# The output projection of the second block's attention as seven products over pairs of tiles

## What was changed

The projection leaves `pe_product` and becomes four pairs (p, p + 4) of seven products, with one chunk of weights each. The operand's three sums per quad (a fourth overwrites the second half of a mixed tile) are made on VectorE in `out_sums`, at steps 37, 38, 41 and 45 of the attention's loop; the first two weight sums at steps 42 and 43. The pairs are put together in a buffer of their own, `gate_out`, and `up_w`, and added to `h`. The rows of the weights are reordered so that each quad's tiles are ready in turn.

```diff
-OUT_ROWS = [0, 1, 2, 3, 4, 6, 7, 5]
+OUT_ROWS = [0, 1, 3, 4, 2, 6, 7, 5]
+OUT_SUMS_AT = [-3, -2, 1, 5]
...
+            def out2_operand(product, q):
+                low, high = mixed[OUT_ROWS[q]], mixed[OUT_ROWS[q + 4]]
+                return {"a": low[:, 0:HALF], "e": high[:, 0:HALF], "f": high[:, HALF:S], "d": low[:, HALF:S],
+                        "c": out_t(0, q), "b": out_t(1, q), "g": out_t(2, q)}[product]
...
-                pe.wait_ge(sem("heads_normed"), 2 * layer + 2)
-                pe.wait_ge(sem("mixed"), 8 * layer + 7)
-                pe_product(pe, "out2", lambda k: mixed[OUT_ROWS[k]], layer,
-                           lambda k: (sem("mixed"), 8 * layer + (8 if k == DT - 1 else 7)))
-                wait_evacuated(pe, "out2", DT - 1, layer=layer)
+                for p in range(DOWN_PAIRS):
+                    seven("out2", layer, p, UP_QUADS, out2_operand,
+                          (lambda product, quad: (sem("out_sums"), 4 * layer + quad + 1)) if p == 0 else None,
+                          "aefdcbg" if p == 0 else "aebdgcf", by_quads=p == 0)
                 ffn("b", 3 * layer + 2, layer)
...
-                    wait_evacuated(act, "out2", 2 * p, layer=layer)
-                    wait_evacuated(act, "out2", 2 * p + 1, layer=layer)
+                    take_first(SEVEN_AT["out2", layer, p])
+                    act.wait_ge(sem("h_mixed"), 8 * layer + 2 * p + 2)
...
+                def out_sums(q):
+
+                    low, high = mixed[OUT_ROWS[q]], mixed[OUT_ROWS[q + 4]]
+                    b11, b12, b21, b22 = (t[:, half:half + HALF] for t in (low, high) for half in (0, HALF))
+                    t3, t2, t4 = (out_t(j, q) for j in range(3))
+                    dve.drain()
+                    nc.vector.tensor_tensor(t3, b22, b12, ALU.subtract)
+                    dve.drain()
+                    nc.vector.tensor_tensor(b12, b12, b11, ALU.subtract)
+                    dve.drain()
+                    nc.vector.tensor_tensor(t2, b22, b12, ALU.subtract)
+                    dve.drain()
+                    nc.vector.tensor_tensor(t4, b21, t2, ALU.subtract).then_inc(sem("out_sums"), 1)
...
+                    if n - ATT_STEPS in OUT_SUMS_AT:
+                        out_sums(OUT_SUMS_AT.index(n - ATT_STEPS))
+                    if n - ATT_STEPS in (2, 3):
+                        next_sums(SEVEN_CHUNK_AT["out2", layer, n - ATT_STEPS - 2])
+                dve.drain()
+                out0 = SEVEN_CHUNK_AT["out2", layer, 0]
+                for p in range(DOWN_PAIRS):
+                    take_pair_of_tiles(SEVEN_AT["out2", layer, p])
+                    dve.drain()
+                    made = gate_out[:, 0:2, :].rearrange("p o s -> p (o s)")
+                    nc.vector.tensor_tensor(h[:, p, :], h[:, p, :], made, ALU.add).then_inc(sem("h_mixed"), 1)
+                    nc.vector.tensor_tensor(h[:, p + 4, :], h[:, p + 4, :], up_w[:, 0, :], ALU.add)\
+                        .then_inc(sem("h_mixed"), 1)
+                    if p < DOWN_PAIRS - 1:
+                        next_sums(out0 + p + 2)
+                    quad_sums(3 * layer + 2, p)
+                    if p == DOWN_PAIRS - 1:
+                        next_sums(out0 + p + 2)
+                    for i in range(2):
+                        dve_add_square(dve, SQUARES["b", layer] + 2 * p + i, square_of[:, i, :])
-                dve.drain()
-                for n, t in enumerate(H_ORDER):
-                    wait_tile(dve, "out2", n, 0, layer)
-                    nc.vector.tensor_tensor(h[:, t, :], h[:, t, :], bank_ap("out2", n), ALU.add)\
-                        .then_inc(evacuated("out2", n), 1)
...
```

More of the change, by code:

```diff
@@ L72 @@
             ("up_b", 22), ("down_b", 12)]
-TILES_2 = [("in_v", 4), ("uq", 4), ("turn", 1), ("uq", 2), ("turn", 1), ("uk", 4), ("uv", 4), ("out2", 8)]
+TILES_2 = [("in_v", 4), ("uq", 4), ("turn", 1), ("uq", 2), ("turn", 1), ("uk", 4), ("uv", 4)]
 LAYER_CHUNKS = sum(n for _, n in CHUNKS_2)
@@ L79 @@
 SHAPES = {"out1": (8, 16, 8, 8),
-          "uq": (3, 9, 6, 6), "out2": (8, 16, 8, 8)}
+          "uq": (3, 9, 6, 6)}
 HALF = S // 2
@@ L109, in seven_order @@
         phases += [("up_a", layer, F_TILES, UP_QUADS), ("down_a", layer, DOWN_PAIRS, DOWN_QUADS),
-                   ("in", layer, IN_PAIRS, UP_QUADS),
+                   ("in", layer, IN_PAIRS, UP_QUADS), ("out2", layer, DOWN_PAIRS, UP_QUADS),
                    ("up_b", layer, F_TILES, UP_QUADS), ("down_b", layer, DOWN_PAIRS, DOWN_QUADS)]
@@ L121, with half_turns @@
 SEVEN_CHUNK_AT = {x[:3]: n for n, x in enumerate(SEVEN_CHUNKS)}
+def half_turns():
+    halves = []
+    for n, (name, _, pair) in enumerate(SEVENS):
+        last = halves[-1] if n else 0
+        halves.append(0 if (name, pair) == ("out2", 0) else last if n == 4 else 1 - last)
+    return halves
+HALVES = half_turns()
 def half_of(number):
-    return (number + (number < 4)) % 2
+    return HALVES[number]
 def half_last(number):
@@ L333, in build @@
         gate_w = arena[:, 26624:27392].rearrange("p (b s) -> p b s", b=3)
+        gate_out = arena[:, 14336:15104].rearrange("p (b s) -> p b s", b=3)
         up_w = sb("up_w", [P, 1, S])
@@ L386, in gate_of, with out_t @@
         def gate_of(number):
+            if SEVENS[number][0] == "out2":
+                return gate_out
             return gate1 if number < FIRST_PAIRS else gate_w
+        def out_t(j, q):
+            at = 7168 + HALF * (3 * q + j) if 3 * q + j < 8 else 4608 if q == 2 else 11264 + HALF * j
+            return arena[:, at:at + HALF]
         def chunk(name, c, it, per_it, layer):
@@ L2181, in lay_out @@
     A["w_uq"], A["w_ukv"] = np.concatenate(w_uq), np.concatenate(w_ukv)
-    A["w_out2"] = np.concatenate([units(f["w_out_2"][layer].reshape(DT, P, D)[OUT_ROWS].reshape(D, D),
-                                        every.reshape(DT, P)[H_ORDER].ravel(), 16)
+    A["w_out2"] = np.concatenate([quads(f["w_out_2"][layer].reshape(DT, P, D)[OUT_ROWS].reshape(D, D),
+                                        [(p, p + 4) for p in range(DOWN_PAIRS)], UP_QUADS)
                                   for layer in range(LAYERS)])
```

## What the kernel has to compute

```python
for l in range(DEPTH_2):
    x = x + 0.5 * swiglu(rmsnorm_2(x, ffn1_norm[l]), ...)
    x = x + token_mixing(rmsnorm_2(x, mix_norm[l]), ...)
    x = x + 0.5 * swiglu(rmsnorm_2(x, ffn2_norm[l]), ...)
# the end of token_mixing:
    mixed = jnp.concatenate([out_a, out_b, out_c], axis=-1)      # 512 x 1024
    return mixed @ w_out                                         # w_out: 1024 x 1024
```

## Baseline

| | |
|---|---|
| Time, median of 3 | 3318.07 us (3317.24 to 3320.73) |
| The profiled execution's own time | 3321.33 us, span 3319.6 us |
| TensorE busy | 3241.1 us, 98% |
| VectorE busy | 1834.6 us, 55% |
| ScalarE busy | 510.7 us, 15% |
| Granted TensorE clock | 0.99 of full speed |
| Chain that ended last, TensorE's share | 90% |
| of it line 776 (seven products) | 71% |
| of it line 497 (`pe_product`) | 6% |

### Its profile

One profiled execution on the slowest core, in us unless ns is written; L12 is line 12 of the kernel. 1 busy time (PEld: TensorE's weight loads), 2 busy tenths in 40 slices (PEclk: granted clock), 3 DMA queues, 4 the chain that ended last, 5 costly groups with the idle time before them and its releaser, 6 DMA issues.

```text
span 3319.6 us, 35282 instructions
## 1 busy us (share of the span) xinstructions
PE 3241.1 (98%) x13972; PEld 2523.3 (76%) x13972; DVE 1834.6 (55%) x3130; ACT 510.7 (15%) x1051; POOL 232.1 (7%) x201
## 2 busy tenths in 40 slices
PE   8999999999999999999999999999999998999998
PEld 3788845788888888874448888888888744488887
DVE  5356825665338764462736664466645537366643
ACT  3111121100001000104621000100001046210000
POOL 2344300000000000002000000000000030000000
PEclk9999999999999999999999999999999999999999
DMA  5244311222222222223012222222222130122221
GB/s 230 77 152 165 131 60 38 77 89 81 85 92 80 85 89 89 89 72 120 1 38 89 89 88 81 86 89 89 86 83 92 66 121 1 51 77 89 89 83 57
DMA packets 43061, 286.13 MB, mean 86 GB/s; under 512 B 5232, under 2 KB 5232, under 8 KB 12048
## 3 DMA queue, kind: packets, MB, share of 16 engines
q1 hardware_dynamic: 38880, 271.14, 23.1%
q0 software_dynamic: 4016, 12.73, 1.2%
HBM read 279.66 MB, written 2.10 MB: 85 GB/s over the span
## 4 chain that ended last, share of the span: by engine, by line
PE 90%; DVE 5%; issue 1%; DVEq 1%; DMA 1%; ACT 1%; POOL 0%; POOLq 0%; SPq 0%; ACTq 0%
PE ps L776 71%; PE ps L497 6%; PE ps L516 5%; PE ps L1096 2%; PE ps L1064 2%; PE ps L1078 1%; PE ps L874 1%; DVE arena L2022 1%; DMA ring<-in_w_ada 1%; DVEq L2035 0%; PE ps L1103 0%; PE ps L1035 0%; PE ps L1028 0%; DVE arena L2039 0%; DVE arena L1792 0%
## 5 line engine op out<-in xcount | busy, mean ns | idle before, releaser
L776 PE MATMUL ps<-arena 128*128 128x256 f32 x5200 | 1192.2, 379 | 5.6 <-POOL arena L676 5.0
L776 PEld LDWEIGHTS ps<-arena 128*128 128x128 f32 x5200 | 988.7, 190 | 142.0 <-POOL arena L676 5.8
L776 PE MATMUL ps<-arena,ring 128*128 128x256 f32 x2576 | 601.0, 379 | 0.0
L776 PEld LDWEIGHTS ps<-arena,ring 128*128 128x128 f32 x2576 | 489.4, 190 | 66.5
L776 PE MATMUL ps<-xn,ring 128*128 128x256 f32 x2272 | 520.4, 380 | 9.6 <-ACT xn L1247 3.7
L776 PEld LDWEIGHTS ps<-xn,ring 128*128 128x128 f32 x2272 | 431.4, 190 | 78.1 <-issue 8.0
L1461 DVE TENSOR_TENSOR arena<-arena,ps 128x512 f32<-128x512 f32 x162 | 111.2, 686 | 526.0 <-PE ps L776 495.4
L1437 DVE TENSOR_TENSOR arena<-ring 128x512 f32<-128x512 f32 x182 | 122.8, 675 | 351.3 <-PE ps L776 350.9
L776 PE MATMUL ps<-xn,arena 128*128 128x256 f32 x1264 | 302.7, 380 | 0.0
L776 PEld LDWEIGHTS ps<-xn,arena 128*128 128x128 f32 x1264 | 240.8, 191 | 33.0
L497 PE MATMUL ps<-arena,ring 128*128 128x512 f32 x456 | 197.2, 593 | 1.6 <-issue 1.6
(11 more groups left out here) (291 smaller groups left out, 2320.8 us busy)
## 6 DMA issues: line engine op xcount, KB each, us to landing
ring<-in_w_up_a SPq DMA_DIRECT2D x44, 1024.0 KB, 4.8
ring<-in_w_up_b SPq DMA_DIRECT2D x44, 1024.0 KB, 4.8
ring<-in_w_ff SPq DMA_DIRECT2D x32, 1024.0 KB, 4.8
ring<-in_w_ada SPq DMA_DIRECT2D x24, 1024.0 KB, 4.8
ring<-in_w_down_a SPq DMA_DIRECT2D x16, 1024.0 KB, 4.8
ring<-in_w_down_b SPq DMA_DIRECT2D x16, 1024.0 KB, 4.8
ring<-in_w_in SPq DMA_DIRECT2D x14, 1024.0 KB, 4.8
ring<-in_w_out SPq DMA_DIRECT2D x12, 1024.0 KB, 4.8
```

Source lines behind the costliest of these rows:

```text
L776: mm = nc.tensor.matmul(out_ap, w, operand(product, quads[i]), start=at not in opened, stop=last_chunk and i == len(quads) - 1, skip_group ...
```

## Timing with the edit

About level: a run takes 0.27% less time than it did.

The changed kernel takes 3309.04 us (median of 11 runs, 3304.58 to 3314.80), the kernel before 3318.09 us in as many runs of its own (3312.51 to 3322.06). The ratio is 0.9973 with a 95% interval of 0.9966 to 0.9981: 9.0 us faster, and between 6.3 and 11.3 us by the interval.

The account below looks back on a forecast made before the run. The prediction took TensorE, busy for 98% of the span, as the bound. Its terms summed to 6.8 + 0.75 - 3.4 = 4.1 us a layer, 8 us over both layers: 3310 us, range 3306 to 3314.

Parts of the forecast that it names:

- 6.8 us of products: Projection: seven products over four quads and four pairs shrink TensorE's own work by 6.8 us a layer.
- 0.75 us of waiting: End of the projection: TensorE no longer waits for VectorE's last addition to h, 0.75 us a layer.
- 3.4 us lost at the attention's end: Attention's last steps: the first and third operand sums together put about 3.4 us a layer on the chain.
- The third sum: Between two copies of turned probabilities, which the weighing waited for: its 2.0 us fall on the chain in full.
- The first sum: Ahead of a reduction where VectorE idles only 0.71 us: exponentials, then ScalarE, come about 1.35 us later.
- The second sum: Attention's last steps: its about 2.0 us on VectorE hide behind ScalarE's work.
- The rival that all sums would queue up in the tail: Four operand and two weight sums queue in the attention's tail, time stays about 3318 us; chance within 0.2%: 0.25.
- the fourth sum: Attention's end: its about 2.0 us on VectorE hide behind the weighing and the first three quads.
- the weight sums: Attention's end: they hide behind the weighing and the first three quads, like the fourth operand sum.

Follow-up runs that it names:

- the second profile of the changed kernel: The changed kernel run once more with nothing changed, as yardstick for the other experiments: 3309.04 us (5 runs), ratio 0.9969 to the kernel before.

## Afterwards

### Why the prediction was right, and the term it lacked

The forecast was 3310 us, 8 us faster, from three terms a layer: 6.8 us of products and 0.75 us of waiting won, 3.4 us lost at the attention's end. Measured were 3309.04 us against 3318.09 us. All three terms were found in the traces, the third a little smaller; a fourth, the clock of TensorE, was not in the sum.

**The main cause.** The projection has an eighth fewer columns to multiply, and it runs into the next feed-forward half without a break. In each layer the chain of work that ended last, from the projection's start through the next half's first pair of output tiles and its row sums, is 61.49 us instead of 69.12 us. Of the 7.63 us, 6.87 us are products (6.8 us forecast) and 0.76 us the wait for the last addition to `h` (0.75 us forecast). They make 15.3 us over two layers.

**What came back.** Four sums of the operand, about 2 us each on VectorE, were put into the attention's last steps. A weighing is the group of 16 TensorE records at the end of a pair of heads that multiplies the probabilities by the values, and a layer has eight. From the start of the sixth to that of the eighth it is 27.91 instead of 24.83 us, 3.08 us a layer where 3.4 us were forecast. The third sum delays the last copy of turned probabilities, for which TensorE waits: with it moved behind that copy, the part took 25.90 us, so it costs 2.01 us (forecast 2.0 us). The remaining 1.07 us are the first sum's (forecast 1.35 us): with all sums behind that copy the part took 24.83 us. The second sum adds nothing, as was forecast. ScalarE's exponentials behind the first sum begin 13.60 us after the sixth weighing instead of 12.40 us, 1.20 us late, and they begin at 1666.43 us, before the second sum's first subtraction at 1667.69 us. By the last weighing 1.07 us of it are left. The first sum was sized a little high: 2.0 us less the 0.71 us that VectorE sat idle would have been 1.3 us, and 1.07 us came through. The chain of the kernel with the third sum moved shows the way: the first sum's four subtractions, then the reduction (its 0.61 us are booked to the drain at line 2091), then ScalarE's exponentials and its two table loads, then TensorE.

```profile
1668.96 1.29 DVE minima L2051 x2
...
1670.94 0.42 DVE arena L2092
...
1672.44 0.43 DVE arena L2098
1672.87 0.61 DVEq L2091
1673.50 0.78 ACT arena L1385 x2
...
1675.45 1.28 ACT L1410
...
1681.39 1.08 PE ps L1105 x8
```

The rival that all sums would queue up in the tail and eat the whole gain, at 3318 us, did not come true: the second and the fourth sum and the weight sums cost nothing that the chain shows.

**The missed term.** The forecast said nothing of TensorE's clock. With the third sum ahead of the last copy TensorE waits 3.41 us ahead of the last weighing instead of 1.39 us. Of the four profiled weighings of the changed kernel three then ran partly at 1.2 GHz and took 5.35, 5.01 and 6.61 us instead of 3.65 us, 6.0 us more over these four, 1.5 us a layer. With the sums alone added to the kernel before, both were slow as well (4.97 and 5.02 us). With the wait at 1.4 us, in the kernel before, in the one with the third sum moved and in the one with all operand sums moved, none of six was. In the latter two VectorE made sums during the weighing, so its work beside TensorE is not what slows it. The Trainium skill, page "TensorE: Matmul & The Clock Gate", Part 1, says that the array's clock is gated by recent activity, with two states of 1.2 and 2.4 GHz, and that where the change falls varies from run to run. The traces agree: of the six weighings behind a wait of 3.41 or 3.42 us one kept the full clock, and in the other five the mean granted clock was 0.57 to 0.76.

**The whole.** By the traces two layers win 2 x (7.63 - 3.08) = 9.1 us, and 3.0 us less than that when the slow weighings are counted, 6.1 us. The measured 9.0 us have an interval of 6.3 to 11.3 us. The net difference shows no loss to the clock that can be told from the spread of the runs. The mean granted clock of a whole execution, averaged over the runs, was 0.9899 in the kernel before (15 runs), and 0.9904 and 0.9896 in two sets of the changed kernel (11 and 5 runs), one above it and one below. The kernel before loses to the clock as well, elsewhere: its third weighing of the second layer took 5.35 us. How much of its loss in the last weighings the changed kernel gets back in other places stays open. So it is in part luck that a sum without the clock came so near to the measured 9.0 us.

That the attention's end costs what was said is shown both ways. The sums alone made the kernel before 6.0 us slower (4.0 to 10.0 us by the interval). The changed kernel with all its operand sums moved behind the last copy took 3300.70 us, 8.3 us less than the changed kernel and 19.8 us less than the kernel before, both run beside it. The last figure is 4.5 us more than the 15.3 us of the chain. The mean granted clock of its five runs was 0.9910 against 0.9899; over some 3320 us with TensorE busy for 98% of them, 0.0011 more clock is by estimate 3 to 4 us. Why the clock was higher there no run shows.

### What to carry to other kernels

When work for the next stage is put into the last steps of a software pipeline, find the last instruction there for which the bounding engine waits, and put the new work behind it: here one number changed in a list, which moved one sum by two steps, was worth 2 us of chain per layer. An engine with long idle times on average may have none in just those steps; here VectorE, busy 55% of the span, had 0.71 us ahead of one reduction and none ahead of the last copies. Dropping one product in eight paid its full share here, 6.87 us of 55.15 us, because the taking of the results hid behind other products: the chain shows no gap up to the next pair. What it pays where the results are waited for was not measured.

### What the hardware showed that was not expected

A wait of TensorE can cost more than its length. The wait meant here is the one ahead of the last weighing in each layer's attention, 16 TensorE records that take 3.65 us at the full clock. Six times in these profiles TensorE idled 3.41 to 3.42 us ahead of it, and five times it then took 4.97 to 6.61 us. The stretch of the worst, in the second profile of the changed kernel, had a mean granted clock of 0.57 (the number ahead of the last two):

```profile
2835.00:2842.00 7.00, 6.92 (x26) 2.59 (x28) 5.11 (x8) 0.00 (x0) 0.00 (x0) 0.57 0.01 2
```

So the wait that grew by 2.0 us cost up to 5.0 us. A short wait does not always keep the clock either: once in the kernel before a weighing behind a wait of 1.41 us took 5.35 us.

```profile
2748.32 5.35 PE L1096 MATMUL ps<-arena 128*64 128x512 f32 x16 [1.41 <-DVE arena L2051]
```
